# First pair's logs, scans and referred sums in the first half of a mixer tile, and two squares ahead of the pooling windows

### Which function is being tuned?

```python
h = rmsnorm(x, norm_mix_g)
q_pre, f_pre, i_pre, g_pre, p = split(h @ w_in)
f = lb + (1 - lb) * sigmoid(f_pre); log_f = log(f); k = 1 - f; q = silu(q_pre)
# per head, over tokens: S_t = diag(f_t) S_{t-1} + k_t v_t^T,  o_t = S_t^T q_t
o = hgrn2_chunkwise(q, k, i_pre, log_f)
o = o * rsqrt(mean(o * o) + EPS) * hgrn_norm_g
o_a = o * silu(g_pre)
o_b = multiscale_pool(p, w_pool, pool_scale)      # trailing means over 2, 4, 8, 16 tokens
x = x + concat(o_a, o_b) @ w_out
x = x + cross_attention(rmsnorm(x), rmsnorm(mem)) # 4 heads, 256 memory tokens
x = x + square(relu(rmsnorm(x) @ w_ff1)) @ w_ff2
y = rmsnorm(x)
```

### Which lines change?

- The gated outputs `og` of all four heads now lie where the mixed channels `mixL` are written, each as float32 in the place of two heads' bfloat16. They no longer share `Db`, so the scan doesn't wait for the mix; instead the gate waits for the output projection of the tile before, and head h > 0 of the mix waits until the mix of the head before it is done.
- In tiles 1 to 3 ScalarE makes the first pair's logs right after the first states' casts, ahead of the SiLU of q, and VectorE makes the first pair's scans, extracts and referred sums between masking the second pair's scores and the second pair's states.
- ScalarE makes the first pair's exponentials ahead of the copies of the pooling projection, in tile 0 as well.
- VectorE's first two residual adds follow the first pair's products.
- GpSimd makes squares 0 and 1 of the next norm ahead of the windows of pooling groups 0 and 1, squares 2 to 7 behind them.

```diff
--- before.py
+++ after.py
@@ -124,7 +124,7 @@
         qx = view(86.5, 2048, BF16, "p (h n j) -> p h n j", h=4, n=4)
         kx = view(88.5, 2048, BF16, "p (h n j) -> p h n j", h=4, n=4)
         mixL = xview(0, 4096, BF16, "p (h t) -> p h t", h=4)
-        og = [Db[:, 0], Db[:, 1], xview(4, 2048), xview(6, 2048)]
+        og = [xview(2 * h, 2048) for h in range(4)]
         sT = xview(8, 2048, BF16, "p (h t) -> p h t", h=2)
         osq = xview(10, 2048, BF16, "p (h t) -> p h t", h=2)
         wps = xview(10, 1024, BF16, "p (g c) -> p g c", g=4)
@@ -978,6 +978,7 @@
                 if back:
                     for n in range(1, 4):
                         states_bf(m, 0, n)
+                    ln_f(T, 0)
                 if i == 1:
                     for g in range(4):
                         b = wait_full(("wf", 0, g))
@@ -1001,13 +1002,14 @@
                 silu_g(i, 3)
                 rs(nxt)
                 copy_v(T, 0)
-                ln_f(T, 0)
+                if i == 0:
+                    ln_f(T, 0)
                 copy_v(T, 2)
                 if back:
                     o_rms(m)
+                exps(i, 0)
                 if i < 3:
                     copy_p(i + 1, range(3))
-                exps(i, 0)
                 if i < 3:
                     copy_p(i + 1, (3,))
                 if i == 0:
@@ -1274,8 +1276,8 @@
                     b = wait_full(("ob", m, h))
                     v.wait_ge(c_in[2], 16)
                     v.wait_ge(s_g, 4 * m + h + 1)
-                    if h < 2:
-                        v.wait_ge(s_ke, 2 * (4 + m) + 2)
+                    if h < 2 and m:
+                        wait_full(("out", m - 1, 7))
                     v.wait_ge(s_osq, 4 * m + h + 1)
                     v.scalar_tensor_tensor(og[h], bank[b], gno[:, h:h + 1], gate[:, h, :], ALU.mult,
                                            ALU.mult).then_inc(s_og, 1)
@@ -1287,6 +1289,8 @@
                 for h in range(4):
                     b, _ = fills["os", m, h]
                     v.wait_ge(s_og, 4 * m + h + 1)
+                    if h:
+                        v.wait_ge(s_mix, 4 * m + h)
                     v.tensor_tensor(mixL[:, h, :], og[h], bank[b], ALU.mult).then_inc(s_mix, 1)
 
             def resid(key, x, dc):
@@ -1300,8 +1304,6 @@
             def scan(i, h):
                 v.wait_ge(s_ln, 4 * (4 + i) + h + 1)
                 v.wait_ge(s_ke, 2 * (4 + i) + h // 2)
-                if i and h < 2:
-                    v.wait_ge(s_mix, 4 * (i - 1) + h + 1)
                 v.tensor_tensor_scan(out=Db[:, h % 2, :], data0=smask[:], data1=Lb[:, h % 2, :], initial=0.0, op0=ALU.mult,
                                      op1=ALU.add).then_inc(s_scan, 1)
 
@@ -1360,6 +1362,10 @@
                     o_gate(m, 0)
                     mask_scores(m, 2)
                     mask_scores(m, 3)
+                    scan(i, 0)
+                    scan(i, 1)
+                    extract(i, 0)
+                    sub(i, 0)
                     states(m, 1)
                     o_gate(m, 1)
                 nxt = f"m{i + 1}" if i < 3 else "X0"
@@ -1378,18 +1384,18 @@
                 norm(nxt, src, hT[(i + 1) % 2], range(4, 8))
                 if back:
                     mix(m)
-                scan(i, 0)
-                scan(i, 1)
-                extract(i, 0)
-                sub(i, 0)
                 if i == 0:
+                    scan(i, 0)
+                    scan(i, 1)
+                    extract(i, 0)
+                    sub(i, 0)
                     copy_A((0, 1))
-                r(0)
-                r(1)
                 mult_qe(i, 0)
                 mult_qe(i, 1)
                 mult_ke(i, 0)
                 mult_kx(i, 0)
+                r(0)
+                r(1)
                 r(2)
                 if i == 0:
                     copy_A((2, 3, 4, 5))
@@ -1550,9 +1556,9 @@
                 b, n = fills[key]
                 p.wait_ge(full[b], n)
 
-            def squares(n, src, ready):
+            def squares(n, src, ready, kcs=range(8)):
                 w = 256 if n == "M" else 512
-                for kc in range(0, 8, 1 if NI[n] else 2):
+                for kc in kcs if NI[n] else range(0, 8, 2):
                     ready(kc)
                     i = 8 * NI[n] + kc
                     if NI[n] > NI["m0"]:
@@ -1688,11 +1694,15 @@
                 if i:
                     kd_of(i - 1, 1)
                     decayed_q(i - 1, 1)
+                def next_squares(kcs):
+                    if i < 3:
+                        squares(f"m{i + 1}", xt[:, MSLOT[i + 1]], loaded(MSLOT[i + 1], (2, 3, 3)[i]), kcs)
+                    else:
+                        squares("X0", xa(0), after_resid(0), kcs)
+
+                next_squares((0, 1))
                 windows(i, (0, 1))
-                if i < 3:
-                    squares(f"m{i + 1}", xt[:, MSLOT[i + 1]], loaded(MSLOT[i + 1], (2, 3, 3)[i]))
-                else:
-                    squares("X0", xa(0), after_resid(0))
+                next_squares(range(2, 8))
                 windows(i, (2, 3))
                 kd_of(i, 0)
                 decayed_q(i, 0)
```

### What did one profiled run look like?

One profiled execution on the slowest core, in us unless ns is written; L12 is line 12 of the kernel. 1 busy time (PEld: TensorE's weight loads), 2 busy tenths in 40 slices (PEclk: granted clock), 3 DMA queues, 4 the chain that ended last, 5 costly groups with the idle time before them and its releaser, 6 DMA issues.

```text
span 1112.2 us, 17407 instructions; the slowest of 8 cores (1106.8 to 1112.2 us)
## 1 busy us (share of the span) xinstructions
PE 970.5 (87%) x4783; PEld 462.0 (42%) x4872; DVE 442.2 (40%) x716; ACT 387.8 (35%) x743; POOL 421.0 (38%) x433
## 2 busy tenths in 40 slices
PE   1868989649879988669999999999999999999996
PEld 0324644324344443334444444444444444444443
DVE  2378423813835727552534433311111111111345
ACT  2366534425435334353655422211111111111343
POOL 3755046246365464501222455433322333333210
PEclk9989999879989998778999999999999999999998
DMA  9999430290130022200500473001800400000224
GB/s 169 293 200 201 73 60 1 86 205 23 48 105 1 1 77 76 39 1 23 130 2 1 76 126 65 1 1 23 130 1 1 77 1 1 1 1 2 76 77 152
DMA packets 16598, 72.94 MB, mean 66 GB/s; under 512 B 2560, under 2 KB 4736, under 8 KB 12032
## 3 DMA queue, kind: packets, MB, share of 16 engines
q0 software_dynamic: 4896, 32.70, 18.3%
q1 hardware_dynamic: 11616, 39.13, 10.7%
HBM read 89.85 MB, written 14.68 MB: 94 GB/s over the span
## 4 chain that ended last, share of the span: by engine, by line
PE 70%; DVE 10%; issue 7%; DMA 5%; ACT 4%; POOL 2%; DVEq 0%; another core or an unknown queue 0%; ACTq 0%; SPq 0%; POOLq 0%
PE psum L349 28%; PE psum L705 19%; PE psum L639 4%; PE psum L657 3%; PE psum L344 3%; PE psum L564 3%; DVE sb_scr L1146 3%; DMA sb_wreg<-w_out 2%; PE psum L363 2%; DMA sb_xt<-xp 2%; DVE sb_scr L1305 2%; PE psum L486 1%; PE psum L438 1%; PE psum L760 1%; DVE sb_scr L1180 1%
## 5 line engine op out<-in xcount | busy, mean ns | idle before, releaser
L349 PE MATMUL psum<-sb_scr,sb_wreg 128*128 128x512 bf16 x1287 | 304.2, 387 | 20.1 <-DVE sb_scr L1146 10.5
L1294 DVE TENSOR_TENSOR sb_xt<-sb_xt,psum 128x512 f32<-128x512 f32 x184 | 124.2, 685 | 338.2 <-PE psum L705 284.3
L1563 POOL TENSOR_TENSOR sb_scr<-sb_xt 128x512 bf16<-128x512 f32 (+1 forms) x132 | 141.8, 1091 | 220.3 <-PE psum L344 151.3
L1731 POOL TENSOR_TENSOR sb_scr<-sb_scr 128x512 bf16<-128x512 f32 x128 | 132.5, 1042 | 243.1 <-ACT sb_scr L1100 243.1
L349 PEld LDWEIGHTS psum<-sb_scr,sb_wreg 128*128 128x128 bf16 x1312 | 128.9, 99 | 179.2 <-issue 34.4
L1100 ACT ACTIVATE sb_scr<-psum 128x512 f32<-128x512 f32 x128 | 76.4, 597 | 348.3 <-PE psum L349 328.6
L705 PE MATMUL psum<-sb_scr,sb_wreg 128*128 128x512 bf16 x723 | 161.9, 379 | 0.9
L1146 DVE SCALAR_TENSOR_TENSOR sb_scr<-sb_xt,sb_gains,psum 128x512 bf16<-128x512 f32 x128 | 86.8, 741 | 71.2 <-ACT psum L799 71.2
L705 PEld LDWEIGHTS psum<-sb_scr,sb_wreg 128*128 128x128 bf16 x736 | 71.9, 98 | 87.3 <-issue 1.6
L344 PE MATMUL psum<-sb_scr,sb_ones 128*128 128x512 bf16 (+1 forms) x152 | 55.6, 399 | 40.9 <-POOL sb_scr L1563 29.7
L639 PE MATMUL psum<-sb_wreg,sb_scr 128*128 128x512 bf16 x251 | 60.5, 393 | 1.1 <-issue 0.9
(11 more groups left out here) (144 smaller groups left out, 1047.7 us busy)
## 6 DMA issues: line engine op xcount, KB each, us to landing
sb_wreg<-w_ff POOLq DMA_DIRECT2D x12, 1024.0 KB, 13.4
sb_xt<-xp SPq DMA_DIRECT2D x16, 512.0 KB, 14.4
sb_xt<-x SPq DMA_DIRECT2D x16, 512.0 KB, 13.9
y<-sb_xt SPq DMA_DIRECT2D x16, 512.0 KB, 3.3
sb_wreg<-w_in POOLq DMA_DIRECT2D x5, 1024.0 KB, 18.9
sb_scr<-w_ff POOLq DMA_DIRECT2D x4, 1024.0 KB, 16.2
sb_wreg<-w_xk POOLq DMA_DIRECT2D x2, 1024.0 KB, 16.1
sb_scr<-w_xv POOLq DMA_DIRECT2D x2, 1024.0 KB, 18.9
```

What stands on the lines that cost most here:

```text
L349: ins = pe.matmul(bank[b], w[:, kc, c0:c0 + 128], src[:, kc, :], start=(kc == 0), stop=(kc == 7))
L1294: v.tensor_tensor(x[:, dc, :], x[:, dc, :], bank[b], ALU.add).then_inc(s_res, 1)
L1563: p.tensor_tensor(sq_at(n, kc)[:, 0:w], src[:, kc, :], src[:, kc, :], ALU.mult).then_inc(s_sq, 1)
L1731: p.tensor_tensor(uT[c % 2][:, fc, :], r, r, ALU.mult).then_inc(s_u, 1)
```

### How fast was the old version?

| | us |
|---|---|
| median of 3 runs (1112.37 to 1116.08) | 1115.49 |
| profiled execution, its own time | 1113.76 |
| its span, slowest core | 1112.2 |
| TensorE matmul busy | 970.5 (87%) |
| VectorE / ScalarE / GpSimd busy | 442.2 / 387.8 / 421.0 |
| TensorE waits for GpSimd's squares (L344 <- L1563), in all | 29.7 |
| TensorE waits for w_out ahead of the fold in tile 1 (L548) | 12.9 |
| TensorE waits for residual adds ahead of a projection (L349 <- L1294) | 2.4 |
| pooling windows of groups 0 and 1 in tile 1, GpSimd | from 230.6 to 239.5 |

### Did it help?

The kernel now needs 0.61% less time.

The changed kernel takes 1107.2 us (median of 5 runs) against 1115.49 us. The ratio of the times is 0.9939 with a 95% interval of 0.9918 to 0.996: faster by about 0.6%. The two medians alone would give 0.9926; the ratio leaves out the runs in which the cores of one die ran at a lower clock (1125.67 and 1202.19 us here). In the profiled executions the spans of the eight cores went from 1106.8 to 1112.2 us (median 1110.8) to 1095.0 to 1104.6 us (median 1101.6).

A forecast was written before the change was run, and what follows sets the result against it. The prediction took TensorE to set the pace where the change acts, stalling in tiles 1 to 3. It summed 11 + 9.5 - 4 - 2 - 1 = 13.5 us less, took off a little, and gave 1103.5 us, between 1096 and 1112.

The forecast's parts named there:

- the early pair: In tiles 1 to 3, the first pair's early logs, scans and referred sums end the second pair sooner: 9.5 us gained.
- tile 0: Pooling copies behind the exponentials move the attention-weight fold and the load of w_out by about 4 us: cost 4 us.
- the squares of tile 2 and tile 1: Squares ahead of pooling windows: tile 2 returns 6 us and tile 3 4.9 us; tile 1 loses 2 us.
- the price of VectorE's moved work: VectorE's 4.6 us in each tile lies mostly in idle time; cost 1 us, together with ScalarE's table loads.
- two table loads on ScalarE: Two more table loads in each tile lie mostly in idle time; cost 1 us, together with VectorE's 4.6 us.

### Why was the prediction right in the sum and wrong in one step?

The prediction was 1103.5 us, within 1096 to 1112, and faster with a chance of 0.87. Measured were 1107.2 us against 1115.5, ratio 0.9939 (0.9918 to 0.996). The direction and the range held; the gain was 7 to 8 us and not 12.

**The main cause of the gain.** TensorE lost four stalls, in whole or in part, and this on all eight cores: 2.4 us for the residual adds at the end of tile 1, 2.3 to 2.4 us for the hyperbolic tangent at the start of tile 3, 2.2 to 3.75 us for GpSimd's first square in tile 3, and 3.3 to 3.6 of 8.7 us for the residual adds ahead of the last mixer scores. In the kernel before, on its slowest core, they read:

```profile
304.47 0.81 PE L349 MATMUL psum<-sb_scr,sb_wreg 128*128 128x512 bf16 x3 [2.39 <-DVE sb_xt L1294]
...
381.66 0.22 PE L500 MATMUL psum<-sb_scr 128*128 128x128 bf16 x1 [2.36 <-ACT sb_scr L805]
...
397.68 0.38 PE L344 MATMUL psum<-sb_scr,sb_ones 128*128 128x512 bf16 x1 [3.45 <-POOL sb_scr L1563]
...
456.13 0.26 PE L500 MATMUL psum<-sb_scr 128*128 128x128 bf16 x1 [8.72 <-DVE sb_xt L1294]
```

The stages, from fixed points in ScalarE's list (the table loads for the tangents and for the norm's logarithm split each tile into a first part and an end), have it so: over the median core the ends of tiles 1, 2 and 3 fell by 2.5, 1.9 and 5.1 us, tile 3's first part by 5.4 us, tile 2's by 1.1 us; tile 0 took 4.5 us more and tile 1's first part 3.9 us more. The sum is -7.6 us.

**Right: the early pair.** Said: with the first pair's logs and scans early, GpSimd no longer slows the second pair's scans, and 9.5 us come back in three places, as a 2 us stall ahead of tile 2 and a 2.4 us stall ahead of tile 3 vanish, the latter with slow matmuls (3.5 us), and 4 of 8.7 us of waiting for residual adds go. Measured: the second pair's scans fell from 3.72 to 2.42 us on every core, and the ends of the tiles by 2.5 + 1.9 + 5.1 = 9.5 us. That the sum is met to the tenth is luck: 1.9 us came where 3.5 were expected, and 5.1 where 4 were, though the wait for the adds itself fell only from 8.7 to 5.4 us on the slowest cores. With the scans of tiles 1 to 3 put back behind the mix and their exponentials behind the pooling copies, the kernel took 1117.8 us.

**Right: tile 0.** Said: 4 us, as the pooling copies stand behind the exponentials and the load of w_out is issued later. Measured: 4.5 us. With those exponentials put back behind the copies in tile 0 alone, the kernel took 1101.8 us (ratio to before 0.9906), with tile 0 5.9 us shorter. So this cost, which was foreseen, could have been avoided by four lines, and it is about as large as the gain that was missing.

**Wrong: the squares of tile 2 and tile 1, and the price of VectorE's moved work.** Said: the early squares return 6 us in tile 2 and 4.9 in tile 3 and cost 2 us in tile 1; two table loads on ScalarE and 4.6 us of VectorE's work, moved to the first part of each tile, lie mostly in idle time and cost 1 us. Tile 3 did return 5.4 us. But tile 2 returned 1.1 us and tile 1 cost 3.9 us, so that 2.6 us came where 9 had been forecast, or 8 with the 1 us for the moved work. The step that failed is the taking of each half of the change by itself: VectorE's idle time was counted as free, and it is the time in which GpSimd now runs the late windows.

Two squares ahead of the windows mean that the windows, too, wait for x. In the changed kernel GpSimd waited for x in tile 2 on all eight cores, by 1.05 to 3.71 us, which it had not done before. The cause lies in a chain in SyncE's list: it writes out the four parts of the tile that the residual adds have finished, and only behind the last of them starts to load the next x into place. On the slowest core the last residual add ends at 315.58, the four write-outs are issued from 301.48 to 315.98, the loads from 316.07, and the squares start at 322.46, some 7 us behind that add:

```profile
301.48 14.50 SPq L1800 DMA_DIRECT2D x_spill<-sb_xt  x4
316.07 3.77 SPq L1803 DMA_DIRECT2D sb_xt<-x  x4
...
322.46 2.04 POOL L1569 TENSOR_TENSOR sb_scr<-sb_xt 128x512 bf16<-128x512 f32 x2 [2.69 <-DMA sb_xt<-x]
```

The windows then end late and squares 2 and 3 behind them. This alone would be bearable: with nothing but the squares moved in the kernel before, tile 2 got back 4.8 us, tile 1 lost 1.3, and the kernel took 1106.0 us. But the other half of the change put VectorE's two scans and the extracts just where the late windows now run. There, on the slowest core in tile 1, a subtraction of GpSimd took 1.98 us and not 1.27, and a copy of 16 columns 1.12 and not 0.20. From the first square of the next norm to the end of the fifth GpSimd needed 15.8 us in tile 1 and in tile 2 (medians over the cores), against 13.9 us with the squares alone moved, where x came nearly as late (square 0 started 24.5 and 9.3 us into the first parts of tiles 1 and 2, against 25.1 and 9.4). With the scans and their exponentials moved away again, and all else of the early squares and early logs kept, it was 13.9 us too, and tile 1 fell by 2.2 us and tile 2 by 4.2 us. So the meeting of scans, windows and squares, which costs GpSimd 1.9 us, is the shown cause of most of the new stall, with the late x as its condition. Within the changed kernel the two cores on which x came earliest in tile 2 had no stall there, and in tile 3, where the windows are over 1.8 us before the scans start, no core had one.

On some cores the clock adds to what such a delay costs. TensorE stood for 3.49 us in tile 1 of the changed kernel's slowest core and for 1.28 us at the same place on one core with the squares alone moved. The stretch just behind, by the granted clock (the column behind the five engines' busy times), in the changed kernel:

```profile
core 7: us, PE busy (x) PEld busy (x) DVE busy (x) ACT busy (x) POOL busy (x), PEclk, DMA share, GB/s
...
267.40:271.00 3.60, 3.53 (x12) 1.43 (x13) 3.13 (x5) 0.00 (x0) 1.97 (x2) 0.64 0.00 0
```

and with the squares alone moved (core 0):

```profile
255.20:259.00 3.80, 3.75 (x24) 1.97 (x25) 1.13 (x4) 0.60 (x1) 2.63 (x3) 1.00 0.00 0
```

Twelve matmuls went through in 3.6 us at a mean clock of 0.64, a mix of the levels 2.4 and 1.2 GHz, and 24 in 3.8 us at 1.00 (not all of the same size). Tile 1's first part took 54.4 us on this core and 51.5 us on the median one. But in tile 1 the clock fell so on only two of the eight cores; on the other six it stayed at 1.00 behind stalls of up to 3.09 us. In tile 2 it fell behind five of the six stalls, to 0.54 to 0.63 over the 3.5 us that follow. This fits that 1.9 us of delay on GpSimd could cost 4.2 us there and 2.2 us in tile 1; the clock's share was not tried by itself.

**Right: ScalarE.** Said: two more table loads in each tile lie in idle time. They took 1.28 us each, and with the rest of the change alone, the squares left where they were, tile 2's first part was 0.8 us shorter than before, not longer.

The Trainium skill, page "SBUF — State Buffer", section "SBUF: two separate sides", states that VectorE and GpSimd share one pair of SBUF ports as an exclusive lock, that a VectorE instruction with two SBUF inputs takes it against a GpSimd instruction that reads SBUF, and that the loser is fully blocked. The scan has two SBUF inputs, and in tile 1 of the slowest core both engines' instructions are stretched while they overlap (GpSimd's as above, the two scans 3.42 us together; 2.33 us where GpSimd is still), so the trace agrees with the sharing; whether one engine is wholly blocked can't be told from these rows.

Open: with squares 2 and 3 put between the two groups' windows the kernel took 1104.1 us, 2 to 3 us less than the changed one, where its mixer stages gained about 6 us over the median core. In its profiled execution what follows the mixer took 1.8 us more (647.8 against 646.0 us), though the code there is the same, and the time is that of the slowest core of eight, while cores differ by up to 10 us in one execution. Why the part behind the mixer varies was not tried.

### What carries over to other kernels?

Two changes that each fill the idle time of one engine can bring two engines together that slow each other: before adding their gains, lay the moved instructions of both on one timeline, and look for VectorE's scans beside GpSimd's work. Here the halves brought 0.59% and 0.44% alone and 0.61% together. Moving an instruction forward in an in-order queue moves its wait forward as well, for all that stands behind it, so ask when its input arrives in each tile and not only in the one where the stall is seen. An edit that is meant for the steady tiles (here the exponentials ahead of the copies) should be left out of the first tile where it costs there; here that was 4.5 us, and 5.9 us came back.

### What did the runs show of the hardware?

- A change of ScalarE's table set cost no more than the load itself. In the changed kernel the load of 1.28 us starts at 323.76, when the casts ahead of it have just ended (322.36 + 1.39 = 323.75), and the logs start at 325.06:

```profile
322.36 1.39 ACT L924 CAST sb_xt<-sb_Sst 128x128 bf16<-128x128 f32 x6
323.76 1.28 ACT L818 ACT_TABLE_LOAD   x1
325.06 1.52 ACT L818 ACTIVATE sb_scr<-sb_scr,sb_small 128x512 f32<-128x512 f32 x2
```

  The Trainium skill, page "ScalarE: Activation LUTs", section "What ACT_TABLE_LOAD costs", gives about 1283 ns for the load, with which this agrees, and about 1380 ns more for a drain, which doesn't show here; an estimate by its figures is 5.3 us in a tile for two more switches, by these rows it is 2.6 us.
- In the changed kernel VectorE's subtraction of 8 columns takes 0.17 us where GpSimd is idle (at 307.78) and 1.01 us beside GpSimd's squares (at 267.37), six times as much; GpSimd's copy of 16 columns takes 0.20 and 1.12 us, its subtraction of 512 columns 1.27 and 1.98 us. The loss is 0.7 to 0.9 us each time, whatever the size, so in proportion short operations lose most when the two engines meet.
